# Pairing three small experts with large ones in a TensorE mixture-of-experts stage, with two products instead of three

**Trace summary.** How to read it: one execution, slowest core, us unless ns; L and a number is a source line. 1 busy time by engine, 2 the same in 40 slices (tenths; PEclk the granted TensorE clock), 3 DMA queues, 4 the chain that set the end, 5 groups by cost and what they waited for, 6 DMA issues and landing times.

```text
span 1725.0 us, 25815 instructions
## 1 busy us (share of the span) xinstructions
PE 1635.5 (95%) x9329; PEld 1406.5 (82%) x9329; DVE 1361.5 (79%) x1740; ACT 1094.7 (63%) x1138; POOL 95.7 (6%) x96
## 2 busy tenths in 40 slices
PE   6989979999998999799999999999999999999994
PEld 5888868999988989588888888888888888888883
DVE  5798986676767754689798889888887897997894
ACT  5555544565653633477777777777776777776773
POOL 1011100112100000000000000000000000000000
PEclk9999989999999999899999999999999999999997
DMA  6576756799985535499999999999999999999995
GB/s 172 161 163 172 171 157 177 178 288 252 292 273 169 153 97 171 160 370 357 360 391 352 369 381 354 377 375 355 376 373 357 383 367 347 394 356 358 393 349 176
DMA packets 264298, 494.98 MB, mean 287 GB/s; under 512 B 11319, under 2 KB 168247, under 8 KB 263922
## 3 DMA queue, kind: packets, MB, share of 16 engines
q1 hardware_dynamic: 249792, 456.39, 75.5%
q0 software_dynamic: 8640, 30.55, 7.9%
q10 hardware_dynamic: 5796, 7.11, 1.2%
HBM read 476.38 MB, written 17.83 MB: 286 GB/s over the span
## 4 chain that ended last, share of the span: by engine, by line
PE 78%; DVE 10%; DMA 5%; ACT 4%; issue 2%; DVEq 0%; POOL 0%; ACTq 0%; SPq 0%; POOLq 0%
PE bank L1450 12%; PE bank L1452 12%; PE bank L1451 12%; PE bank L1472 6%; PE bank L1471 6%; PE bank L1473 6%; PE bank L1041 6%; PE bank L1042 6%; PE bank L1043 6%; ACT part L398 2%; DVE raw_r L405 2%; DVE part L405 2%; PE bank L1424 1%; DMA out_dram<-raw_w 1%; DMA raw_w<-in_ssd_w_in_dram 1%
## 5 line engine op out<-in xcount | busy, mean ns | idle before, releaser
L2161 DVE TENSOR_TENSOR raw_r<-raw_w,part 128x2048 fp32r<-128x2048 f32 x336 | 759.7, 2290 | 129.9 <-ACT part L951 122.1
L951 ACT ACTIVATE part<-raw_w 128x2048 fp32r<-128x2048 f32 x336 | 636.0, 1917 | 155.7 <-DMA raw_w<-in_moe_w_gu_dram 118.5
L1450 PE MATMUL bank<-part,xh 128*128 128x512 f32 x896 | 358.5, 400 | 1.8 <-DVE xl L2116 1.8
L1452 PE MATMUL bank<-part,xl 128*128 128x512 f32 x896 | 354.6, 396 | 0.0
L1451 PE MATMUL bank<-raw_r,xh 128*128 128x512 f32 x896 | 354.6, 396 | 0.0
L1041 PE MATMUL bank<-ah,part 128*128 128x264 f32 x928 | 275.4, 297 | 9.3 <-DVE xT L1796 4.6
L1043 PE MATMUL bank<-al,part 128*128 128x264 f32 x928 | 266.5, 287 | 0.0
L1450 PEld LDWEIGHTS bank<-part,xh 128*128 128x128 f32 x896 | 168.5, 188 | 41.3 <-issue 2.0
L1452 PEld LDWEIGHTS bank<-part,xl 128*128 128x128 f32 x896 | 168.5, 188 | 41.0
L1451 PEld LDWEIGHTS bank<-raw_r,xh 128*128 128x128 f32 x896 | 168.8, 188 | 39.1
L1041 PEld LDWEIGHTS bank<-ah,part 128*128 128x128 f32 x928 | 179.2, 193 | 15.0 <-issue 7.4
(11 more groups left out here) (407 smaller groups left out, 2134.7 us busy)
## 6 DMA issues: line engine op xcount, KB each, us to landing
raw_w<-in_moe_w_gu_dram SPq DMA_DIRECT2D x227, 1024.0 KB, 5.6
raw_w<-in_moe_w_down_dram SPq DMA_DIRECT2D x112, 1024.0 KB, 5.0
raw_w<-in_ffn_w_gu_dram SPq DMA_DIRECT2D x44, 512.0 KB, 7.3
raw_w<-in_ssd_w_in_dram SPq DMA_DIRECT2D x20, 1024.0 KB, 5.3
raw_w<-in_sgu_w_in_dram SPq DMA_DIRECT2D x16, 1024.0 KB, 7.2
raw_w<-in_ffn_w_down_dram SPq DMA_DIRECT2D x16, 704.0 KB, 7.8
raw_w<-in_state_ssm_dram SPq DMA_DIRECT2D x16, 512.0 KB, 6.7
raw_w<-in_ssd_w_out_dram SPq DMA_DIRECT2D x8, 1024.0 KB, 5.8
```

The lines of the kernel that those rows point to most:

```text
L951: act.activation(first_half(ND + n, 0, SLOT), raw_w[:, q, :], ACT.Copy).then_inc(S("part1"), 1)
L1450: mm(out, xh[:, k, :], w[0][:, kk, c], start=(k == 0), stop=False)
L1452: ins = mm(out, xl[:, k, :], w[0][:, kk, c], start=False, stop=(k == DT - 1))
L2161: tt(second_half(ND + n, 0, SLOT), raw_w[:, q, :], first_half(ND + n, 0, SLOT).bitcast(F32), ALU.subtract).then_inc(S("part2"), 1)
```

**Starting point.**

| what | before |
|---|---|
| median of 3 runs | 1721.2 us (1718.95 to 1725.08) |
| profiled execution, its own time | 1726.77 us |
| its span | 1725.0 us |
| PE busy | 1635.5 us, 95% |
| DVE busy | 1361.5 us, 79% |
| ACT busy | 1094.7 us, 63% |
| PE's share of the chain that ended last | 78% |
| HBM read | 476.38 MB |
| 1 MB loads of expert weights | 227 of w_gu, 112 of w_down; median 5.6 and 5.0 us to landing |

**Task.**

```python
def swiglu(h, w_gu, w_down, d_ff):
    gu = h @ w_gu                      # 1024 x 7168 per expert
    return (jax.nn.silu(gu[..., :d_ff]) * gu[..., d_ff:]) @ w_down   # 3584 x 1024

def moe_swiglu(h, w_router, w_gu, w_down):
    logits = (h @ w_router).astype(jnp.float32)
    top_v, top_i = lax.top_k(logits, TOP_K)          # 2 of 8
    gates = jax.nn.softmax(top_v, axis=-1)
    combine = jnp.sum(jax.nn.one_hot(top_i, N_EXPERTS, dtype=jnp.float32) * gates[..., None], axis=-2)
    out = jnp.zeros(h.shape, jnp.float32)
    for e in range(N_EXPERTS):
        out = out + combine[..., e:e + 1] * swiglu(h, w_gu[e], w_down[e], D_FF_EXPERT).astype(jnp.float32)
    return out.astype(h.dtype)
...
    y_prompt = rmsnorm(hp, norm_final)
```

**Patch.** The experts 1 to 7 are ranked by their number of tokens, and the three with fewest become small items of at most 64 tokens (tokens above 64 go to a further, large item). A small item's 128 stationary columns hold the first part of its 64 rows and the second part of the same rows side by side, so one product with the first part of the weights gives both; a second product, on 64 of the columns, adds the second part of the weights. Both halves of the result are then summed, for the hidden rows by a product with a matrix of two stacked identities, for the output by two indirect additions to DRAM. The small item's tiles alternate with those of a large item, four and four for w_gu and one and one for w_down, in a loop over three pairs; the loop over the other items follows. The last item's rows are not added in DRAM: the sum is read back before, and the rows are put in their places by 12 products and added on chip.

The core of the diff:

```diff
+PAIRS = 3
+FEW = CAP // 2
...
+        cbuf = at("cbuf", [P, 2, 512], XT_AT)
+        gs = at("gs", [P, 3, 256], XT_AT + 4 * 2048)
+        hx2 = scratch[:, 1024:1536].rearrange("p (u n) -> p u n", u=2)
+        x12 = at("x12", [P, DT, CAP], ARENA_AT + 4 * 2 * ET * CAP, F32R)
+        xg2 = atok[:, 1, :]
+        yt2 = atok[:, 2, :]
+        GROW_AT = 2 * ET * CAP + 3 * D + 3 * CAP
+        hE2 = [at(f"hE2_{c}", [P, 4, CAP], at_, F32R) for c, at_ in enumerate(
+            [XT_AT + 4 * 1024, XT_AT + 4 * 1536, A_AT + 4 * 1536, ARENA_AT + 4 * GROW_AT, ARENA_AT + 4 * (GROW_AT + 512),
...
+        TURNS = [(1, "GS", 0), (2, "GS", 1), (5, "IDXL", 0), (8, "U", 0), (9, "U", 1), (15, "T", 0), (16, "U", 6),
+                 (17, "U", 7), (21, "IDXS", 0), (23, "T", 1), (24, "U", 8), (31, "T", 2), (32, "U", 2), (33, "U", 9),
+                 (35, "U", 3), (39, "T", 3), (40, "U", 10), (47, "T", 4), (48, "U", 4), (49, "U", 11), (51, "U", 5),
+                 (55, "T", 5), (56, "U", 12), (57, "T", 6), (58, "U", 13), (64, "GA", 0), (66, "GA", 1)]
+        USE = {(what, k): u for u, (_, what, k) in enumerate(TURNS)}
+        PU = len(TURNS)
...
+        def tile_at(s_):
+            if s_ < 56:
+                return s_ % 8 < 4, 4 * (s_ // 8) + s_ % 4
+            return s_ % 2 == 0, 28 + (s_ - 56) // 2
...
+            for s_ in range(4):
+                sp.wait_ge(*read(ND + s_ - RING))
+                expert_tile(0, eslot[s_][0], s_)
             sp.wait_ge(S("items_ready"), 1)
-            n_items = sp.value_load(iti[0:1, ITEMS:ITEMS + 1], min_val=E, max_val=E + MORE)
-            with sp.If(n_items > E):
-                with sp.Fori(E, n_items) as item:
-                    e = sp.value_load(iti[0:1, bass.ds(item, 1)], min_val=0, max_val=E - 1)
-                    expert(e, item)
-
-            expert(0, n_items, AHEAD)
-
-            sp.wait_ge(S("sum_ok"), n_items + 1)
+            few = sp.value_load(iti[0:1, 1:2], min_val=0, max_val=E - 1)
+            for s_ in range(4, RING):
+                sp.wait_ge(*read(ND + s_ - RING))
+                expert_tile(few, eslot[s_][0], s_ - 4)
+            of_pair(0, few, range(RING, 2 * ETILES), lambda n: n)
+            with sp.Fori(1, PAIRS) as p:
+                many = sp.value_load(iti[0:1, bass.ds(p + 3, 1)], min_val=0, max_val=E - 1)
+                few = sp.value_load(iti[0:1, bass.ds(p + 1, 1)], min_val=0, max_val=E - 1)
+                of_pair(many, few, range(2 * ETILES), lambda n: p * (2 * ETILES) + n)
...
+            with pool.Fori(0, PAIRS) as p:
+                pool.wait_ge(S("idx_ready"), p + 2)
+                pool.wait_ge(S("m_mm"), p * PU + FIRST)
+                gather()
+                pool.wait_ge(few_idx[0], p + few_idx[1])
+                pool.wait_ge(S("m_mm"), p * PU + (FIRST + USE["GS", 1] + 1))
+                gather_few()
+                pool.wait_ge(S("cur_ready"), p + 1)
+                pool.wait_ge(S("e_y"), p * 2 + 4)
+                add(yt, sidx[:, 0:1])
+                pool.wait_ge(S("summed"), p * 48 + 16)
+                pool.nop().then_inc(S("sum_ok"), 1)
+                pool.wait_ge(few_cur[0], p + few_cur[1])
+                pool.wait_ge(e_few[0], p * 2 + e_few[1])
+                add(yt2[0:FEW, :], sidx2[0:FEW, 0:1])
+                pool.wait_ge(S("summed"), p * 48 + 32)
+                add(yt2[FEW:CAP, :], sidx2[0:FEW, 0:1])
+                pool.wait_ge(S("summed"), p * 48 + 48)
+                pool.nop().then_inc(signal("few_ok"), 1)
...
+            pool.wait_ge(S("idx_ready"), last + 2)
+            pool.wait_ge(S("m_mm"), last * USES + (FIRST + PAIRS * (PU - USES)))
+            gather()
...
+                def few_rows(half):
+                    act.activation(cbuf[:, half, :], psum[2 + half][:, :], ACT.Copy).then_inc(signal("s_raw"), 1)
+                def few_gate(c):
+                    u = USE["U", c]
+                    act.activation(gs[:, GATE_AT[c], :], turned_up(u)[:, 0:256], ACT.Silu).then_inc(signal(f"free{turned_p(u)}"), 1)
+                def few_first(c):
+                    u = USE["U", 7 + c]
+                    b = turned_p(u)
+                    act.wait_ge(few_free[b][0], p * (PU6 if b == 6 else PU7) + (few_free[b][1] + u // 2 + 1))
+                    act.activation(hE2[c][:, :, 0:FEW], hx2[:, c % 2, :].rearrange("p (i t) -> p i t", i=4), ACT.Copy
+                                   ).then_inc(signal("s_first"), 1)
...
+                        if what == "U":
+                            pe.wait_ge(s_raw[0], p * 14 + (s_raw[1] + ROW_AT[k]))
+                        freed(bank, u // 2)
+                        if what in ("IDXL", "IDXS"):
+                            find(bank)
+                        if what == "GS":
+                            gather_few(k, bank)
+                        if what == "GA":
+                            gather(k, bank)
+                        if what == "T":
+                            for b in range(4):
+                                ins = tr(psum[bank][:, P * b:P * b + P], hx[:, k % 2, P * b:P * b + P], ident[:, :])
+                            ins.then_inc(S("m_mm"), 1)
...
+                        for half in range(2):
+                            c = slice(512 * half, 512 * half + 512)
+                            if e_t < 28:
+                                first, final = k == 0, k == DT - 1
+                                out = psum[(0 if large else 2) + half]
+                                x1, x2 = (xh[:, k, :], xl[:, k, :]) if large else (x12[:, k, :], x12[:, k, 0:FEW])
+                            else:
+                                first, final = kf == 0, kf == ET - 1
+                                out = psum[(4 if large else 2) + half]
+                                x1, x2 = (hEh[:, kf, :], hEl[:, kf, :]) if large else (hE2[kf // 4][:, kf % 4, :], hE2[kf // 4][:, kf % 4, 0:FEW])
+                            if large:
+                                mm(out[:, :], x1, w[0][:, kk, c], start=first, stop=False)
+                                mm(out[:, :], x1, w[1][:, kk, c], start=False, stop=False)
+                                ins = mm(out[:, :], x2, w[0][:, kk, c], start=False, stop=final)
+                            elif final:
+                                mm(out[0:FEW, :], x2, w[1][:, kk, c], start=False, stop=False)
+                                ins = mm(out[:, :], x1, w[0][:, kk, c], start=False, stop=True)
+                            else:
+                                mm(out[:, :], x1, w[0][:, kk, c], start=first, stop=False)
+                                ins = mm(out[0:FEW, :], x2, w[1][:, kk, c], start=False, stop=False)
+                    ins.then_inc(S("w_used"), 1)
+                    turn_of(s_)
...
+            pe.wait_ge(*again("last_of", 1))
+            for half in range(2):
+                pe.wait_ge(*again("last_2", half + 1))
+                for n in range(3):
+                    out = psum[(0, 1, 2, 3, 6, 7)[2 * n + half]][0:ROWS[n], :]
+                    mm(out, last_of[:, n, 0:ROWS[n]], yh[:, half, :], start=True, stop=False)
+                    mm(out, last_of[:, n, 0:ROWS[n]], yl[:, half, :], start=False, stop=True).then_inc(signal("last_mm"), 1)
...
+            step(dve.memset(key[:, 0:1], -1.0))
+            sq8 = (P, E, E)
+            step(tt(beats, key.unsqueeze(2).to_broadcast(sq8), key.unsqueeze(1).to_broadcast(sq8), ALU.is_gt))
+            step(dve.tensor_reduce(slotno[:, 0:E], beats, AX, ALU.add))
+            own.did(ts(few64, slotno[:, 0:E], 0.5, float(FEW), ALU.is_gt, ALU.mult))
+            own.did(ts(among, slotno[:, 0:E], PAIRS + 0.5, None, ALU.is_lt))
+            own.settle()
+            step(tt(few64, few64, among, ALU.mult))
...
+            jw = (P, ITEMS - 1, GOT)
+            step(tt(OJ, iota[:, 1:ITEMS].unsqueeze(2).to_broadcast(jw), slotno.unsqueeze(1).to_broadcast(jw), ALU.is_equal))
+            def placed(src, dst):
                 step(tt(OX, OJ, src.unsqueeze(1).to_broadcast(jw), ALU.mult))
                 step(dve.tensor_reduce(dst, OX, AX, ALU.add))
+            placed(ev, itf[:, 1:ITEMS])
             own.did(dve.tensor_copy(iti[0:1, 0:ITEMS], itf[0:1, :]))
             own.settle()
             dve.nop().then_inc(S("e_y"), 2)
             dve.nop().then_inc(S("items_ready"), 1)
-            n_items = dve.value_load(iti[0:1, ITEMS:ITEMS + 1], min_val=E, max_val=E + MORE)
-
+            for n in range(3):
+                placed(Q[:, n, :], Aall[:, n, 1:ITEMS])
+            for n in range(3):
+                placed(gw2[:, n, :], Gall[:, n, 1:ITEMS])
...
+                def few_product(c):
+                    u, ug = USE["U", 7 + c], USE["U", c]
+                    b = turned_p(ug)
+                    dve.wait_ge(S("m_mm"), p * PU + (FIRST + u + 1))
+                    dve.wait_ge(free[b][0], p * (PU6 if b == 6 else PU7) + (free[b][1] + ug // 2 + 1))
```

(111 more changed lines are left out.)

403 lines of the change are left out of this document (337 added, 66 removed).

**Outcome.** The edit saved 1.2% of the run time.

| what | before | after |
|---|---|---|
| median of the runs | 1723.1 us (1719.0 to 1726.4) | 1701.9 us (1698.0 to 1711.0) |
| span of the profiled execution | 1725.0 us | 1696.2 us |
| PE busy | 1635.5 us | 1572.3 us |
| DVE busy | 1361.5 us | 1361.6 us |
| PE's share of the chain that ended last | 78% | 65% |

The ratio after to before is 0.9882, with a 95% interval of 0.9861 to 0.9902: faster, by 21 us in the medians, where 59 us were forecast (1662 from the 1721.2 us known then). The time lies just above the top of the forecast range, 1700 us.

A forecast was written before the change was run, and what follows sets the result against it. It took TensorE, VectorE and DMA as near-equal limits, 224 us a pair: 57 us less for three pairs, about 5 us lost at the start and 6 won at the end, giving 1662 us, range 1630 to 1700.

The forecast's parts named there:

- TensorE bound the experts before: Expert stage before the change: PE busy throughout, products 0.233 us apart, some 122 us an expert, 977 us for eight.
- TensorE's own work in a pair, 208 us: Pair of experts: 196 us of products plus about 12 us of transposes, gathers and new sums, 208 us instead of 243.
- Three limits within 5%, so 224 us a pair: Pair of experts: TensorE, VectorE and DMA lie close and wait for each other; 224 us a pair, 19 us less.
- the loads with 220 us: Weight loads of a pair: 88 MB, held back by the seven-slot ring today, speeding up to an estimated 400 GB/s.
- VectorE was taken at 208 to 212 us: VectorE in a pair: splits at 2.29 us a tile, 192 us, plus about 7 us an expert and some added work.
- Start and end: Before and after the experts: longer making of the lists costs about 5 us; a dropped scatter and wait return about 6.
- The strongest way to the other side: Third small expert has over 64 tokens, adding an item of 122 us: about 1785 us; slower overall had chance 0.13.

**Why the forecast had the direction and not the size.**

**The cause.** Dropping one of three products from the three small experts takes 39.2 us of TensorE's work (168 products of 0.2333 us) out of each pair of experts, but the pairs became only 9.7 us shorter, 245.2 to 235.5 us. With the third product put back into the new form (one run), a pair took 257.0 us: the form itself costs 11.8 us, and the product returns 21.5 us instead of 39.2. The rest is lost in waits of TensorE and in the low clock behind some of them. Over TensorE's own work three pairs lost 65 us. The largest part that a run shows comes from the order of work on ScalarE and VectorE: what TensorE needs next (copies of a small expert's sums, the freeing of a bank) stood behind the split of the tile three ahead, which waited for its load. With that work put ahead of the splits, and nothing else changed, the kernel took 1670.9 us instead of 1701.9, and the three pairs 679.0 instead of 706.5. The loads account for some 14 us more, and 24 remain.

**TensorE bound the experts before.** Right: its products started 0.233 us apart without a gap, 122.6 us an expert.

**TensorE's own work in a pair, 208 us.** Too small by 6 us. Products make 196.0 us as reckoned, but the turns, the small work between tiles, are 17.8 us a pair, not 12: most of it 14 sums of row halves, next to the transposes and gathers there were before (9.5 us for two experts). TensorE's own work is 213.8 us.

**Three limits within 5%, so 224 us a pair.** This is the step that failed. The forecast took the slowest of three engines' own times, the loads with 220 us, and added 4 us for their waits for each other. Each limit was about right by itself. VectorE was taken at 208 to 212 us and was busy 208 us a pair. The loads were taken at 400 GB/s, and with the right order they run at 399 to 400. But the allowance of 4 us was a guess without a mechanism; a pair took 235.5 us, 11.5 us more, 35 us in three. The mechanism can be read in the listing of the loops. A slot of the ring is loaded again when TensorE has used its tile, seven tiles earlier, and ScalarE splits three tiles ahead. So at the first turn of a group of large tiles the load of the tile that is split first was asked for some 8.4 us before (three small tiles of 1.87 and one large of 2.8 us). Landing (7.4 us in the median), split (1.92) and copy (0.58) end only after 9.9 us. With three products on small tiles too, the turn came 11.2 us after the asking, and TensorE did not wait for a copy, although such loads still took 6.7 us there; with one product it came after 5.6 us (three tiles of 0.93 and one of 2.8), and TensorE waited 51.9 us for copies instead of 16.6. It is mainly the time that TensorE used to give the others that shrank, and less the landing that grew. The forecast had no term for it: it compared the engines' sums, and not this chain with the time between asking and use.

The Trainium skill, "PSUM — Partial Sum Buffer", section "Engine vs sequencer instructions", says that the queues of ScalarE and VectorE are strict FIFO. The trace agrees: the copy that TensorE waited 2.12 us for began only behind a split held up by its load, though the sums it reads were complete before.

**The low clock was not in the forecast.** After a wait of 2.1 us the next products started 0.43 us apart for some 5 us, at a granted clock of 0.51, and loads fell to 334 and then 127 GB/s, since TensorE frees the slots. It did not follow every such wait: behind one of 2.15 and one of 2.92 us the clock stayed at full speed. Of the 65 us that three pairs took over TensorE's own 641, 41 were idle time and up to 19 this. With only one product for the small experts, 39 us less work a pair, a pair took 239.1 us instead of 235.5: TensorE idled 129 us instead of 41 in three pairs, and its mean clock fell from 0.97 to 0.93. That the clock makes the difference between no gain and a loss is worked out from these two numbers and not tried alone.

**The loads.** They are the second limit, not the first. Halving those of the small experts took 13.6 us off three pairs in the changed kernel (1689.3 us in all), and 13.9 with the order put right (1651.0 against 1670.9 us in all), where they had been running at 399 to 400 GB/s. It did not shorten the landing of the large tiles that the copies stood behind (7.5 us), nor TensorE's wait for the copies, 16.6 us in both; it saved mostly in the w_down part.

The Trainium skill, "HBM Reference", "Specifications (TRN2)", has a core that streams alone at about 425 GB/s, well above its share of 358 when both cores of a pair stream. This kernel runs alone and, with the order put right, held 399 GB/s over 679 us, with 410 in its best stretches: above the share, and below the skill's figure.

**Start and end.** The forecast was 5 us lost at the start, for the longer making of the lists, and 6 won at the end. In the traces the first expert product begins 2.8 us later (724.2 against 721.4 us) although the work ahead of the lists ended 2.2 us sooner, and from the last product of an expert to the end there are 18.9 us instead of 22.8, as the last scatter (6.4 us in the chain) and the read of the sum behind it (4.5 us) are gone. The first is 5.0 us of longer lists and right; the second gave 3.9 us of the 6. They were read from the traces and not tried alone.

**The strongest way to the other side,** a small expert with over 64 tokens and an item more, did not come: 252 splits in pairs and 84 in single items are exactly three pairs and two.

**What stays open.** With the order right and half the small loads, three pairs still take 24 us above TensorE's own work. TensorE idles 16 of them; that time, 10 of the 16 ahead of the first product behind a pair, was not traced to one cause. VectorE is then busy 624 of 665 us, and no run relieved it.

**What to carry to other kernels.**

Where an engine in order both prepares data far ahead and serves the engine that sets the pace, put the service first in each step: a split that waits for a load must not stand ahead of a copy that is needed now. When work is taken from the bounding engine, the time between the asking for a load and the use of what stands behind it shrinks with it (here from 11.2 to 8.4 us, against 9.9 for landing, split and copy). Work that out for each place where the engines meet; a few per cent over the slowest engine's sum does not cover it. Products taken away are worth their time only while TensorE stays busy, and idle time can cost more again at the low clock.

**What the runs showed of the hardware that was not expected.**

- Less work on TensorE made the kernel slower: 2520 instructions instead of 3025 in three pairs, and 717 us instead of 707, with a mean granted clock of 0.93 instead of 0.97.
- One wait of 2.1 us was followed by about 5 us at the lower clock; at the same kind of turn in the same trace waits of 2.15 and 2.92 us were not. The length of the wait alone does not decide it here.
- A DMA busy share near 1 does not mean that the loads can go no faster: it was 0.99 at 369 GB/s before, 1.00 at 384 GB/s after the change and 1.02 at 399 GB/s with the order put right.
- With every second load halved the rate fell from 384 to 299 GB/s, and the 1 MB loads that the copies stood behind still took 7.5 us to land, against 7.4.
